# Input rows turned raw, g_mix folded into the split input weights, each row's root applied at the read

## The edit

The rows of x are no longer scaled before they are turned: TensorE turns them as they land. g_mix is loaded as a column for each chunk and multiplied into the weights when they are cut, which is done in four instructions of one chunk each instead of one instruction of four. The root of a prompt row becomes the scale of the instruction that reads its product, and that of a sample row the factor in the sum of its two partial products. The k and v weights come in two transfers, behind the first two tiles of x. Squares, roots, copies and splits are put in another order on ScalarE and VectorE, the turned tiles in other banks, products of the first pass stand between the turnings, and the transfers of g_out and b_gu are issued later. On GpSimd the ALiBi table (not shown) is built ahead of the transfers of the constants instead of behind them; its instructions are the same.

```diff
--- before.py
+++ after.py
@@ -190,16 +190,17 @@
...
+    gain_mT = at("gain_mT", [P, KC], F32, small + 192)
...
+    def in_landed(n):
+        w = ORDER[n // 2]
+        return kv_rest_landed if w == 3 and n % 2 else raw_landed[w]
+
+    def gain_of(n, k):
+        c = (n % 2) * HALFK + k
+        return gain_mT[:, c:c + 1]
+
+    def write_hi(act, n, s, h, cols, hi_sem, wait_used):
+        act.wait_ge(in_landed(n), 16)
         if n >= LEAD:
             wait_used(act, n - LEAD)
-        nc.scalar.activation(half_hi[n % LEAD][:, :, 0:cols], raw_half(s, h, cols), ACT.Copy).then_inc(hi_sem, 1)
-
-    def write_lo(dve, n, s, h, cols, hi_sem, lo_sem, wait_used, landed_value):
-        dve.wait_ge(raw_landed[s], landed_value)
+        for k in range(HALFK):
+            last = nc.scalar.activation(half_hi[n % LEAD][:, k, 0:cols], raw_half(s, h, cols)[:, k, :], ACT.Copy,
+                                        scale=gain_of(n, k))
+        last.then_inc(hi_sem, 1)
+
+    def write_lo(dve, n, s, h, cols, hi_sem, lo_sem, wait_used):
+        dve.wait_ge(in_landed(n), 16)
         dve.wait_ge(hi_sem, n + 1)
         if n >= LEAD:
             wait_used(dve, n - LEAD)
-        nc.vector.tensor_tensor(half_lo[n % LEAD][:, :, 0:cols], raw_half(s, h, cols),
-                                half_hi[n % LEAD][:, :, 0:cols].bitcast(F32), ALU.subtract).then_inc(lo_sem, 1)
+        for k in range(HALFK):
+            last = nc.vector.scalar_tensor_tensor(half_lo[n % LEAD][:, k, 0:cols], raw_half(s, h, cols)[:, k, :], gain_of(n, k),
+                                                  half_hi[n % LEAD][:, k, 0:cols].bitcast(F32), ALU.mult, ALU.subtract)
+        last.then_inc(lo_sem, 1)
...
-    def turned_before(t):
-        return max(t, 1)
+    def turned_banks(t):
+        return (0, 4, 6, 0, 4)[t]
...
+            kv_col, kv_cols = sum(IN_COLS[:3]), IN_COLS[3]
             for t in range(TILES):
                 sp.dma_start(uq[0:ROWS[t], t, :], tokens(x_p, x_s, t)).then_inc(x_landed[t], 16)
-
-            for w in ORDER:
+                if t < 2:
+                    rows = slice(t * HALFK, (t + 1) * HALFK)
+                    sp.dma_start(raw[3][:, rows, 0:kv_cols], w_in_v[:, rows, kv_col:kv_col + kv_cols]).then_inc(
+                        kv_rest_landed if t else raw_landed[3], 16)
+
+            for w in ORDER[1:]:
...
-            act.dma_start(gain[:], g_mix[0:1, :].to_broadcast([P, D])).then_inc(gain_landed, 16)
-            for t in range(TILES):
+            with nc.allow_non_contiguous_dma(reason="a column of gains for each chunk"):
+                act.dma_start(gain_mT[:], g_mix[0].rearrange("(c p) -> p c", p=P)).then_inc(gain_landed, 16)
+
+            def x_root(t):
                 R = ROWS[t]
                 act.wait_ge(x_landed[t], 16)
-                if t == 1:
-                    for q in range(NQ):
-                        act.dma_start(bias_f[q * E:(q + 1) * E, :], b_gu[0, :, q * CB:(q + 1) * CB]).then_inc(bias_landed0, 16)
                 mine(nc.scalar.activation(x_squares[0:R, :], uq[0:R, t, :], ACT.Square, accum_out=ss(t)))
                 mine.settle()
                 nc.scalar.activation(ss(t), ss(t), ACT.Sqrt, scale=1.0 / D, bias=EPS).then_inc(x_ss, 1)
 
-            for t in range(TILES):
-                R = ROWS[t]
+            def x_turned(t):
+                R, b = ROWS[t], turned_banks(t)
                 act.wait_ge(xT_banked, t + 1)
-                b = 2 * (t % 4)
                 for j in range(2):
                     last = nc.scalar.activation(turned_part(t, j, 0),
                                                 bank[:, b + j, 0:4 * R].rearrange("p (c r) -> p c r", c=4), ACT.Copy)
                 last.then_inc(xT_hi_ready, 1)
-                if t == 2:
-                    z_hi(act, 0)
-
-                    act.wait_ge(x_normed, TILES)
-                    act.dma_start(gain_o[:, 0:CB], g_out_a[0:1, :].to_broadcast([P, CB])).then_inc(gain_landed, 16)
-                    act.dma_start(gain_o[:, CB:2 * CB], g_out_b[0:1, :].to_broadcast([P, CB])).then_inc(gain_landed, 16)
-            for n in range(1, LEAD):
-                z_hi(act, n)
-            act.wait_ge(bias_plus_one, 1)
-            nc.scalar.activation(bias_h[:], bias_f[:], ACT.Copy).then_inc(bias_cut, 1)
+
+            x_root(0)
+            x_turned(0)
+            act.wait_ge(gain_landed, 16)
+            z_hi(act, 0)
+            x_turned(1)
+            z_hi(act, 1)
+            x_root(1)
+            x_turned(2)
+            x_root(2)
+            x_turned(3)
+            x_root(3)
+            x_turned(4)
+            x_root(4)
+            act.wait_ge(x_ss, TILES)
+            act.dma_start(gain_o[:, 0:CB], g_out_a[0:1, :].to_broadcast([P, CB])).then_inc(gain_landed, 16)
+            act.dma_start(gain_o[:, CB:2 * CB], g_out_b[0:1, :].to_broadcast([P, CB])).then_inc(gain_landed, 16)
+            for q in range(NQ):
+                act.dma_start(bias_f[q * E:(q + 1) * E, :], b_gu[0, :, q * CB:(q + 1) * CB]).then_inc(bias_landed0, 16)
+            z_hi(act, 2)
...
+                if i == 0:
+                    act.wait_ge(x_rooted, t + 1)
+                root = rstd(t) if t < NT else 1.0
                 if w == 1 and t == 0:
                     act.wait_ge(bias_stored, 32)
                 if w == 0:
-                    ins = nc.scalar.activation(uq[0:R, t, 0:CB], src, ACT.Gelu_apprx_tanh)
+                    ins = nc.scalar.activation(uq[0:R, t, 0:CB], src, ACT.Gelu_apprx_tanh, scale=root)
...
                 read(0, t)
+            act.wait_ge(bias_plus_one, 1)
+            nc.scalar.activation(bias_h[:], bias_f[:], ACT.Copy).then_inc(bias_cut, 1)
             z_hi(act, 4)
             read(1, 0)
...
-            dve.wait_ge(gain_landed, 16)
-            for t in range(TILES):
-                R = ROWS[t]
+
+            def x_inverse(t):
                 dve.wait_ge(x_ss, t + 1)
-                mine(nc.vector.reciprocal(rstd(t), ss(t)))
-                mine.settle()
-                mine(nc.vector.scalar_tensor_tensor(uq[0:R, t, :], uq[0:R, t, :], rstd(t), gain[0:R, :],
-                                               ALU.mult, ALU.mult), x_normed)
+                mine(nc.vector.reciprocal(rstd(t), ss(t)), x_rooted)
+
+            def x_low(t):
+                R, b = ROWS[t], turned_banks(t)
+                dve.wait_ge(xT_hi_ready, t + 1)
+                for j in range(2):
+                    last = nc.vector.tensor_tensor(turned_part(t, j, 1),
+                                                   bank[:, b + j, 0:4 * R].rearrange("p (c r) -> p c r", c=4),
+                                                   turned_part(t, j, 0).bitcast(F32), ALU.subtract)
+                last.then_inc(xT_lo_ready, 1)
...
+            x_inverse(0)
+            x_low(0)
+            dve.wait_ge(gain_landed, 16)
+            z_lo(dve, 0)
+            x_low(1)
             z_lo(dve, 1)
+            x_inverse(1)
+            x_low(2)
+            x_inverse(2)
+            x_low(3)
+            x_inverse(3)
+            x_low(4)
+            x_inverse(4)
+            z_lo(dve, 2)
+            dve.wait_ge(x_rooted, TILES)
             dve.wait_ge(bias_landed0, 16 * NQ)
             mine(nc.vector.tensor_scalar(bias_f[2 * E:4 * E, :], bias_f[2 * E:4 * E, :], 1.0, None, ALU.add), bias_plus_one)
-            z_lo(dve, 2)
+            z_lo(dve, 3)
+            sample_sum(0)
             dve.wait_ge(bias_cut, 1)
             mine(nc.vector.tensor_tensor(bias_l[:], bias_f[:], bias_h[:].bitcast(F32), ALU.subtract), bias_low)
-            z_lo(dve, 3)
-            sample_sum(0)
             z_lo(dve, 4)
...
             pe.wait_ge(ident_ready, 1)
-            for t in range(TILES):
-                R = ROWS[t]
-                pe.wait_ge(x_normed, t + 1)
-                if t == 4:
-                    pe.wait_ge(xT_hi_ready, 1)
-                    pe.wait_ge(xT_lo_ready, 1)
+
+            def turn_in(t):
+                R, b = ROWS[t], turned_banks(t)
+                pe.wait_ge(x_landed[t], 16)
+                if t >= 3:
+                    pe.wait_ge(xT_hi_ready, t - 2)
+                    pe.wait_ge(xT_lo_ready, t - 2)
                 for c in range(KC):
-                    last = nc.tensor.transpose(bank[:, 2 * (t % 4) + c // 4, (c % 4) * R:(c % 4 + 1) * R],
+                    last = nc.tensor.transpose(bank[:, b + c // 4, (c % 4) * R:(c % 4 + 1) * R],
                                                uq[0:R, t, c * P:(c + 1) * P], ident[0:R, 0:R])
                 last.then_inc(xT_banked, 1)
...
+                    pe.wait_ge(xT_hi_ready, t + 1)
+                    pe.wait_ge(xT_lo_ready, t + 1)
...
+            turn_in(0)
+            turn_in(1)
+            z(0, 0, 0)
+            turn_in(2)
+            z(0, 0, 1)
+            turn_in(3)
+            both(0, 1)
+            turn_in(4)
+            for t in range(2, TILES):
```

(67 more changed lines are left out.)

7 lines of the change are left out of this document (removed).

## What the kernel has to compute

```python
def rmsnorm(x, g):
    y = x * rsqrt(mean(x * x, axis=-1) + EPS)
    return y * g

def layer_forward(h, ...):
    z = rmsnorm(h, g_mix) @ w_in                 # h: 512 prompt rows + 8 sample rows, 1024 wide; w_in: 1024 x 1792
    u  = gelu(z[:, :512])
    va = layernorm(gelu(z[:, 512:1024]), ln_v_g, ln_v_b)
    q, k, vb = z[:, 1024:1536], z[:, 1536:1664], z[:, 1664:1792]
    ya = chunk_mlp(u, va, w_sp, b_sp)            # 8 groups of 64 channels, chunks of 128 positions
    yb = sliding_window_attention(q, k, vb, sinks)
    h = h + concat(rmsnorm(ya, g_out_a), rmsnorm(yb, g_out_b)) @ w_o
    h = h + moe(rmsnorm(h, g_moe))               # top 4 of 32 experts
    h = h + sigmoid(rmsnorm(h, g_ple) @ w_ple_gate) * (ple @ w_ple_proj)
    return h

y = rmsnorm(layer_forward(...), g_final)
```

## Baseline

| | |
|---|---|
| time, median of 3 runs | 1495.93 us (1495.89 to 1500.62) |
| span of the profiled execution | 1492.5 us |
| TensorE (PE) matmul busy | 1431.0 us (96%) |
| VectorE (DVE) busy | 1240.5 us (83%) |
| ScalarE (ACT) busy | 1039.8 us (70%) |
| GpSimd (POOL) busy | 206.0 us (14%) |
| TensorE matmul busy in 0 to 10, 10 to 20, 20 to 25, 25 to 30 us | 0.00, 6.66, 2.31, 5.00 us |
| data moved in 0 to 10, 10 to 20, 20 to 25 us | 264, 293, 386 GB/s |

### Profiler output for the unedited kernel

How to read it: one execution, slowest core, us unless ns; L and a number is a source line. 1 busy time by engine, 2 the same in 40 slices (tenths; PEclk the granted TensorE clock), 3 DMA queues, 4 the chain that set the end, 5 groups by cost and what they waited for, 6 DMA issues and landing times. The chain is left out here.

```text
span 1492.5 us, 21068 instructions
## 1 busy us (share of the span) xinstructions
PE 1431.0 (96%) x6853; PEld 1168.5 (78%) x6853; DVE 1240.5 (83%) x1059; ACT 1039.8 (70%) x978; POOL 206.0 (14%) x270
## 2 busy tenths in 40 slices
PE   5989996899999999999999999999999999999996
PEld 5768774688888888888888888888888888888674
DVE  4337846799999899999999999899999999998976
ACT  5468613577777777777777777777777777777654
POOL 6000014301111111111111111111111111110000
PEclk9999997899999999999999999999999999999998
DMA  9023423799999999999999999999999999998631
GB/s 329 26 68 104 169 86 150 295 414 398 377 381 369 377 377 371 385 380 362 379 375 369 370 376 374 368 371 381 371 380 374 373 375 378 375 377 291 237 132 43
DMA packets 109048, 465.88 MB, mean 312 GB/s; under 512 B 19434, under 2 KB 25074, under 8 KB 76250
## 3 DMA queue, kind: packets, MB, share of 16 engines
q1 hardware_dynamic: 93482, 445.24, 78.3%
q0 software_dynamic: 14912, 18.94, 3.6%
q10 hardware_dynamic: 624, 1.31, 0.3%
HBM read 457.50 MB, written 24.96 MB: 323 GB/s over the span
## 5 line engine op out<-in xcount | busy, mean ns | idle before, releaser
L1653 DVE TENSOR_TENSOR pair_lo<-w_slot,pair_hi 128x2048 fp32r<-128x2048 f32 x384 | 870.8, 2290 | 99.8 <-ACT pair_hi L1186 99.8
L1186 ACT ACTIVATE pair_hi<-w_slot 128x2048 fp32r<-128x2048 f32 x384 | 737.4, 1922 | 238.1 <-PE bank L2315 168.5
L2312 PE MATMUL bank<-pair_hi,xg_hi 128*128 128x512 f32 x1024 | 279.9, 396 | 1.8 <-issue 1.8
L2312 PE MATMUL bank<-pair_hi,xg_lo 128*128 128x512 f32 x1024 | 275.4, 391 | 0.0
L2315 PE MATMUL bank<-pair_lo,xg_hi 128*128 128x512 f32 x1024 | 274.9, 391 | 0.0
L2312 PEld LDWEIGHTS bank<-pair_hi,xg_hi 128*128 128x128 f32 x1024 | 191.3, 189 | 47.9 <-issue 10.0
L2312 PEld LDWEIGHTS bank<-pair_hi,xg_lo 128*128 128x128 f32 x1024 | 193.5, 189 | 40.8
L2315 PEld LDWEIGHTS bank<-pair_lo,xg_hi 128*128 128x128 f32 x1024 | 192.9, 188 | 40.0
L2333 PE MATMUL bank<-pair_hi,aT_hi 128*128 128x512 f32 x496 | 135.8, 396 | 0.0
L2338 PE MATMUL bank<-pair_lo,aT_hi 128*128 128x512 f32 x496 | 133.0, 390 | 0.0
L2333 PE MATMUL bank<-pair_hi,aT_lo 128*128 128x512 f32 x496 | 132.9, 390 | 0.0
(11 more groups left out here) (350 smaller groups left out, 1459.2 us busy)
## 6 DMA issues: line engine op xcount, KB each, us to landing
w_slot<-in_w_gu SPq DMA_DIRECT2D x256, 1024.0 KB, 7.0
w_slot<-in_w_dn SPq DMA_DIRECT2D x128, 1024.0 KB, 7.1
raw<-in_w_in SPq DMA_DIRECT2D x3, 2048.0 KB, 22.6
y_in<-expert_rows SPq DMA_DIRECT2D x3, 2048.0 KB, 10.8
raw<-in_w_o SPq DMA_DIRECT2D x2, 2048.0 KB, 8.9
raw<-in_w_ple_gate SPq DMA_DIRECT2D x2, 2048.0 KB, 12.4
uq<-in_x_prompt SPq DMA_DIRECT2D x4, 512.0 KB, 8.1
x_rows<-in_x_prompt SPq DMA_DIRECT2D x4, 512.0 KB, 5.2
```

What stands on the lines that cost most here:

```text
L1186: nc.scalar.activation(pair_hi[pair(b, k)][:], w_slot[k + down][:], ACT.Copy).then_inc(hi_ready, 1)
L1653: mine(nc.vector.tensor_tensor(pair_lo[pair(b, k)][:], w_slot[k + down][:], pair_hi[pair(b, k)][:].bitcast(F32), ALU.subtract), lo_ready)
L2312: nc.tensor.matmul(bank[:, n, :], x[:, c, :], w_hi[:, n * CB:(n + 1) * CB], start=False, stop=False)
```

## On the chip

Slower: a run takes 0.74% more time than it did.

The changed kernel took 1507.63 us (median of 4 runs, 1504.8 to 1509.18) against 1496.12 us for the kernel before beside it: ratio 1.0074, 95% interval 1.0061 to 1.0087, about 11 us slower. Five more runs on another chip gave 1505.71 us against 1495.84 (ratio 1.0068, 1.0055 to 1.0081). The profiled execution spans 1503.2 us; that of before spanned 1492.5.

A forecast was written before the change was run, and what follows sets the result against it. The prediction took the order of work on TensorE and ScalarE, not the weights' bytes, to bound the stage. It summed 1495.9 + 1 (later pass end) + 1 + 0.6 (longer splits) = 1498.5 us, range 1492 to 1503.

The forecast's parts named there:

- TensorE stalls behind two tiles because the reads stand behind the last root, six transfer issues and a split: First k and v pass: two alternating banks allow only two tiles before a read; first read 1.5 to 2 us later.
- The price of 0.60 us for a piece of the split: First q weight split on ScalarE: four pieces of 512 columns at 0.60 us each, ending at 30.0 us.
- The first product starts at about 13 us: Start of the first pass: tile 0 can be turned, cut and multiplied at 13 us, 11 us earlier.
- The pass ends about 1 us later: First k and v pass: runs to 39.6 us, against about 38.4 before, after a first read at 30.6.
- Longer splits: about 1 us at the second half of the q weights and perhaps another later: Weight splits: ScalarE 1.92 to 2.4 us, VectorE 2.29 to about 2.8; about 1 us at second q half, perhaps another later.
- Behind the first pass everything only shifts with TensorE: After the input passes: the experts' stage, bound by TensorE, only shifts; no further loss in the sum.
- The strongest other side, 1490 us by an early end of the roots: First pass: early roots, q weights by 22 us, reads at 24 keep 5 to 6 us; faster by over 0.3%: chance 0.2.

## Afterwards

### Why the prediction was wrong

The forecast was 1498.5 us, within 0.3% of before; measured were 1507.6 and 1505.7 (before: 1496.1 and 1495.8), 10 to 11.5 us slower. The main cause of the measured outcome is that the order of the early work makes the first pass, the products of k and v, end 3.3 us late although it starts 8.3 us early, and the loss then grows to 9.6 us by 135 us. Mending only the order brings 1505.7 to 1497.3 us on the same chip: the first two reads of products go ahead of the next weight split, the transfers of b_gu are issued earlier and those of g_out behind that split, and the ALiBi table goes back behind the constants. The second cause is how each weight half is cut now, in four pieces with g_mix multiplied into each: with the order mended, one piece without g_mix took 1493.3 us, some 4 us less. With both gone the rest of the idea gains: 1493.3 against 1497.0 us, 1 to 5 us by the interval.

Point by point:

- **TensorE stalls behind two tiles because the reads stand behind the last root, six transfer issues and a split.** Right. It idled 7.6 us (forecast some 7), the clock was at 0.50 of full behind that, and the rest of the pass took 9.0 us, as counted. The price of 0.60 us for a piece of the split was that of a read from PSUM; it is 0.64. With two reads moved ahead the kernel took 1502.1 us.
- **The first product starts at about 13 us.** Too early: 15.4. The step that failed here is that moving the ALiBi table on GpSimd had no term in the sum. Its two selects of 1.95 us ran beside VectorE's first low split and stretched it from 1.67 to 5.19 us. With the table put back behind the constants the first product started at 11.8 and the kernel took 1502.4 us.
- **The pass ends about 1 us later.** It was 3.3 us, and 2.5 of them came from the same selects: the last root was done at 26.75 us where 25.0 had been counted, and at 24.17 with the table put back, where the pass ended 0.8 us late, as forecast.
- **Longer splits: about 1 us at the second half of the q weights and perhaps another later.** The first was right (+1.1 us). The later ones, for which 0.6 us stood in the sum, were under-sized: another 1.3 us at the first turned probabilities and 1.3 at a later wait for turned probabilities. TensorE's wait for the first falls from 2.9 to 1.8 us when the splits are in one piece without g_mix, and the second wait is gone. Pieces alone, without g_mix, cost the kernel before 3.8 us by the medians (interval 1.5 to 4.6).
- **Behind the first pass everything only shifts with TensorE.** This step failed most clearly in its mechanism. The loading of the two cache windows, old keys and values in transfers over 127 partitions, is a serial chain of 51 us on one transfer queue, and TensorE already waited 3.4 us for its end before. The change started it 7.2 us late: 4.6 us from the late pass and split, some 2.5 because the stores of the cut b_gu, now behind the sample sums, come first on that queue. Holding the window back by 8.6 us in the kernel before, and nothing else, cost 7.5 us. In the changed kernel TensorE was itself 5.75 us late by then, so the windows added only 1.7 us of wait and about 0.9 at the lower clock to that.
- **The strongest other side, 1490 us by an early end of the roots.** Not met. Even with its order mended and nothing else the kernel came to 1497.3 us.

The windows are not the only path. With them spread over the DMA engines in both kernels, the changed one was still 8.9 us slower by the medians (1499.2 against 1490.3) and about 7 by the mean ratios to the kernel before on the same chip: TensorE's own chain of splits was late as well. Either chain alone makes most of the loss, so their shares cannot be added. Not settled is the price of the b_gu stores: moved to another queue they gave 3.8 us or more where 2.3 were expected; in the trace 2.5 us are theirs and 1.7 came from selects that met the first split less (3.57 us instead of 5.19), but whether the other executions had that too is not shown. Open too is what sets the short dips of the clock, which lie differently from kernel to kernel and cost about one to two us each.

### What to carry to other kernels

An earlier start is worth only what the next in-order queue lets through: follow the first result to its reader, and look for what stands in front of that reader in its engine's program. Before calling what follows "shifted", look in the profile for every wait that ends on another chain, here a transfer queue held for 23 us at a time, and trace that chain back to its start. Cutting an instruction in pieces to give each its own factor has two prices, the cuts and the factor: in the weight splits they were 0.5 and 0.6 us a split, and some 4 us of the kernel together. The same factor in the turned rows gave a full kernel of 1488.1 us, which is not shown to be faster than the old kernel once both spread their windows (1490.3). And when work moves on an engine that seems idle, ask what it runs beside: the table on GpSimd was taken for free and cost 2.5 us of the first pass.

### What the runs showed of the hardware

- Two GpSimd selects beside VectorE's two-input instructions: 5.19 us for four pieces that take 1.67 alone. With a plain subtraction of 1024 columns VectorE took 1.65 instead of 1.22 us and the select 2.74 instead of 1.95. A GpSimd product of one table with a constant that was already running (9.99 to 10.84 us) stretched a piece that began at 10.11 only from 0.47 to 0.56 us; but one that began within a VectorE subtraction of 2048 columns, in the kernel before at 28.7 us, took 2.52 us, where the shortest of the eight took 0.84.
- One transfer over 127 partitions moved at 22 GB/s and held the next issue on its queue for 23 us; as 112 and 15 partitions the next issue came after about 1.2 us. That edit alone took the kernel before from 1496.7 to 1490.3 us.
- ScalarE's copy of 2048 columns took 1.92 us in one instruction, 2.19 in four and 2.56 in four with a scale from memory; VectorE's subtraction took 2.29, 2.50 and, with the factor, 2.74.
